# Rows of the first expert block: prompt rows gathered after tile 3, sample rows placed by products

**Trace summary.** One profiled execution on the slowest core, in us unless ns is written; L12 is line 12 of the kernel. 1 busy time (PEld: TensorE's weight loads), 2 busy tenths in 40 slices (PEclk: granted clock), 3 DMA queues, 4 the chain that ended last, 5 costly groups with the idle time before them and its releaser, 6 DMA issues.

```text
span 1479.0 us, 21078 instructions
## 1 busy us (share of the span) xinstructions
PE 1430.0 (97%) x6853; PEld 1166.6 (79%) x6853; DVE 1240.6 (84%) x1060; ACT 1040.3 (70%) x979; POOL 201.9 (14%) x270
## 2 busy tenths in 40 slices
PE   6999895999999999999999999999999999999997
PEld 6778684788888888888888888888888888888675
DVE  5347846999899899999999998989989989999876
ACT  5477513677777777777777777777777777777755
POOL 3200024211111111111111111111111111110000
PEclk9999997999999999999999999999999999999999
DMA  8113415899999999999999999999999999998641
GB/s 306 53 67 105 182 76 196 333 413 401 383 376 373 374 376 372 378 380 368 374 377 367 371 377 370 374 373 374 378 374 379 372 372 379 368 377 292 238 159 44
DMA packets 109065, 465.89 MB, mean 315 GB/s; under 512 B 19450, under 2 KB 25090, under 8 KB 76266
## 3 DMA queue, kind: packets, MB, share of 16 engines
q1 hardware_dynamic: 93978, 446.03, 79.8%
q0 software_dynamic: 14912, 18.94, 3.7%
q10 hardware_dynamic: 144, 0.52, 0.1%
HBM read 457.50 MB, written 24.96 MB: 326 GB/s over the span
## 4 chain that ended last, share of the span: by engine, by line
PE 91%; DVE 4%; ACT 2%; DMA 1%; issue 1%; DVEq 0%; ACTq 0%; SPq 0%; POOLq 0%
PE bank L2393 32%; PE bank L2396 16%; PE bank L2414 15%; PE bank L78 10%; PE bank L2419 8%; PE bank L2361 2%; PE bank L2372 2%; PE bank L90 1%; PE bank L2384 1%; PE bank L2088 1%; DMA w_slot<-in_w_dn 1%; PE bank L2298 1%; PE bank L2483 1%; DMA xg<-hn_rows,idx_in 0%; PE bank L2057 0%
## 5 line engine op out<-in xcount | busy, mean ns | idle before, releaser
L1715 DVE TENSOR_TENSOR pair_lo<-w_slot,pair_hi 128x2048 fp32r<-128x2048 f32 x384 | 870.4, 2288 | 100.3 <-ACT pair_hi L1223 100.2
L1223 ACT ACTIVATE pair_hi<-w_slot 128x2048 fp32r<-128x2048 f32 x384 | 737.3, 1922 | 237.2 <-PE bank L2396 168.2
L2393 PE MATMUL bank<-pair_hi,xg_hi 128*128 128x512 f32 x992 | 270.6, 395 | 1.8 <-issue 1.8
L2393 PE MATMUL bank<-pair_hi,xg_lo 128*128 128x512 f32 x992 | 266.6, 391 | 0.0
L2396 PE MATMUL bank<-pair_lo,xg_hi 128*128 128x512 f32 x992 | 265.8, 390 | 0.0
L2393 PEld LDWEIGHTS bank<-pair_hi,xg_hi 128*128 128x128 f32 x992 | 184.2, 188 | 46.8 <-issue 9.7
L2393 PEld LDWEIGHTS bank<-pair_hi,xg_lo 128*128 128x128 f32 x992 | 186.8, 188 | 39.6
L2396 PEld LDWEIGHTS bank<-pair_lo,xg_hi 128*128 128x128 f32 x992 | 186.5, 188 | 39.4
L2414 PE MATMUL bank<-pair_hi,aT_hi 128*128 128x512 f32 x496 | 135.6, 395 | 0.0
L2419 PE MATMUL bank<-pair_lo,aT_hi 128*128 128x512 f32 x496 | 132.8, 390 | 0.0
L2414 PE MATMUL bank<-pair_hi,aT_lo 128*128 128x512 f32 x496 | 132.6, 389 | 0.0
(11 more groups left out here) (364 smaller groups left out, 1500.6 us busy)
## 6 DMA issues: line engine op xcount, KB each, us to landing
w_slot<-in_w_gu SPq DMA_DIRECT2D x256, 1024.0 KB, 7.1
w_slot<-in_w_dn SPq DMA_DIRECT2D x128, 1024.0 KB, 7.1
raw<-in_w_in SPq DMA_DIRECT2D x3, 2048.0 KB, 14.8
y_in<-expert_rows SPq DMA_DIRECT2D x3, 2048.0 KB, 11.0
raw<-in_w_o SPq DMA_DIRECT2D x2, 2048.0 KB, 20.4
raw<-in_w_ple_gate SPq DMA_DIRECT2D x2, 2048.0 KB, 12.2
uq<-in_x_prompt SPq DMA_DIRECT2D x4, 512.0 KB, 8.3
x_rows<-in_x_prompt SPq DMA_DIRECT2D x4, 512.0 KB, 6.4
```

Source lines behind the costliest of these rows:

```text
L1223: nc.scalar.activation(pair_hi[pair(b, k)][:], w_slot[k + down][:], ACT.Copy).then_inc(hi_ready, 1)
L1715: mine(nc.vector.tensor_tensor(pair_lo[pair(b, k)][:], w_slot[k + down][:], pair_hi[pair(b, k)][:].bitcast(F32), ALU.subtract), lo_ready)
L2393: nc.tensor.matmul(bank[:, n, :], x[:, c, :], w_hi[:, n * CB:(n + 1) * CB], start=False, stop=False)
```

**Starting point.**

| what | value |
|---|---|
| median of 3 runs | 1481.04 us (1481.0 to 1481.45) |
| profiled execution, its own time | 1480.58 us |
| span in that profile | 1479.0 us |
| PE (TensorE matmul) busy | 1430.0 us, 97% of the span |
| DVE (VectorE) busy | 1240.6 us, 84% |
| ACT (ScalarE) busy | 1040.3 us, 70% |
| POOL (GpSimd) busy | 201.9 us, 14% |
| PE busy, 231 to 246 us | 8.58 of 15.00 us, granted clock 0.70 |
| PE busy, 246 to 257.1 us | 2.69 of 11.10 us, granted clock 0.50 |
| PE busy, 400 to 600 us | 200.00 of 200.00 us, granted clock 1.00 |

**Computes.**

```python
h = h + mix
h = h + moe(rmsnorm(h, g_moe))          # 520 rows x 1024
# moe:
logits = x @ w_router + b_router        # 32 experts
top_val, top_idx = lax.top_k(logits, 4)
gates = softmax(top_val)
# each expert: its rows in blocks of 128
hid = xb @ w_gu[e] + b_gu[e]            # 1024 -> 2048
y   = clamped_swiglu(hid) @ w_dn[e] + b_dn[e]
out[row] += y * gate
# then the per-layer embedding and the final norm
```

**Modification.**

- The sample tile's logits are taken from rows without the norm's scale and are multiplied by the scale (`h_rstd_at`) when the router's bias is added. The scaled sample rows (`hn_s`) come later.
- Block 0's list holds prompt rows alone and is ready once tile 3 is placed; the gather then fetches prompt rows only, before the bias transfers on GpSimd's queue.
- The sample rows of block 0 come by a product of `hn_s` with a one-hot matrix (`select_samples`), into the same banks in which the gathered rows are then turned, by products with the identity (`turn_x_first`).
- Block 0's rows are turned and split by halves of four chunks; the first products wait for the first half alone.
- On VectorE the slot arithmetic (`place_rows`) of tiles 3 and 4, the split of weight piece 1 and the gate values come later, the clearing of `xg` earlier.

The diff with its context cut:

```diff
@@ -474,7 +474,14 @@
     hn = [at(f"hn_{i}", [P, D], F32, MAIN + 2 * XT_B + TILES * 2 * CB * 4 + i * D * 4) for i in range(2)]
+    hn_s = at("hn_s", [NS, D], F32, SIDE + 12288)
     NB2 = OVER + 2
...
+    def normed(t):
+        return hn_s[:] if t == NT else hn[t % 2][:]
...
+    def to_turn(t):
+        return hn[1][0:NS, :] if t == NT else hn[t % 2][:]
@@ -520,7 +527,11 @@
         dve.wait_ge(logit_done, t + 1)
-        mine(nc.vector.tensor_tensor(logits[0:R, t, :], bank[0:R, 6, 0:E], b_r[0:R, :], ALU.add), logit_read)
+        if t < NT:
+            mine(nc.vector.tensor_tensor(logits[0:R, t, :], bank[0:R, 6, 0:E], b_r[0:R, :], ALU.add), logit_read)
+        else:
+            mine(nc.vector.scalar_tensor_tensor(logits[0:R, t, :], bank[0:R, 6, 0:E], h_rstd_at(t), b_r[0:R, :],
+                                                ALU.mult, ALU.add), logit_read)
         mine.settle()
@@ -548,10 +559,10 @@
                                      ALU.is_equal, ALU.mult), place_read)
-        if t == NT:
...
-            dve.wait_ge(count_done, 1)
-            mine(nc.vector.tensor_scalar(idx_in[:, 0:1], bank[:, 0, 0:1], float(NOWHERE), None, ALU.add), xg_clear)
...
+    def place_rows(mine, t):
+        R = ROWS[t]
+        mine.settle()
         mine(nc.vector.tensor_tensor(logits[0:R, t, :], slot_e[0:R, t, :], beyond[0:R, t, :], ALU.add))
@@ -600,6 +611,10 @@
+    first_turned, FIRST_TURNED = count_done, 3
+    first_hi, FIRST_HI, FIRST_HI_AT = hnT_ready, 1, TILES + 1
+    first_lo, FIRST_LO_AT = hn_ready, TILES + 2
@@ -755,8 +770,8 @@
                     sp.dma_start(x_res[NT], x_s).then_inc(x_res_landed[0], 16)
-                sp.wait_ge(hn_ready, t + 1)
-                sp.dma_start(rows_of(hn_rows, t), hn[t % 2][0:ROWS[t], :]).then_inc(hn_stored[t % 2], 16)
+                sp.wait_ge(hn_ready, t + 2 if t == NT else t + 1)
+                sp.dma_start(rows_of(hn_rows, t), normed(t)[0:ROWS[t], :]).then_inc(hn_stored[t % 2], 16)
             expert0(range(4, 8))
@@ -899,18 +914,16 @@
                 scatter(t, slot_i)
+            last_token, last_row = pool.to_reg(TOK - 1), pool.to_reg(TOPK * TOK - 1)
+            pool.wait_ge(xg_clear, 1)
+            for i in range(2):
+                pool.wait_ge(hn_stored[i], 16 * len(range(i, NT, 2)))
+            pool.wait_ge(xg_clear, 2)
+            pool.indirect_dma_start(xg[:], None, hn_rows[0:SEQ, :], bass.IndirectOffsetOnAxis(idx_in[:, 0:1], 0),
+                                    bounds_check=SEQ - 1, oob_is_err=False).then_inc(xg_landed, 16)
             pool.wait_ge(bias_clear, 1)
...
-            last_token, last_row = pool.to_reg(TOK - 1), pool.to_reg(TOPK * TOK - 1)
-            pool.wait_ge(xg_clear, 1)
-            for i in range(2):
-                pool.wait_ge(hn_stored[i], 16 * len(range(i, TILES, 2)))
-            pool.wait_ge(xg_clear, 2)
-            pool.indirect_dma_start(xg[:], None, hn_rows, bass.IndirectOffsetOnAxis(idx_in[:, 0:1], 0),
-                                    bounds_check=last_token, oob_is_err=False).then_inc(xg_landed, 16)
             for t in (NT - 1, NT):
@@ -926,6 +939,8 @@
+            pool.wait_ge(hn_stored[0], 16 * len(range(0, TILES, 2)))
@@ -1229,6 +1244,12 @@
+            def x_hi_first():
+                act.wait_ge(first_turned, FIRST_TURNED)
+                nc.scalar.activation(xg_hi[:, 0:4, :], bank[:, 4, :], ACT.Copy).then_inc(first_hi, FIRST_HI)
+                act.wait_ge(xg_turned, 1)
+                nc.scalar.activation(xg_hi[:, 4:8, :], bank[:, 5, :], ACT.Copy).then_inc(xg_hi_ready, 1)
@@ -1277,13 +1298,13 @@
             for i in range(2):
-                act.wait_ge(hn_stored[i], 16 * len(range(i, TILES, 2)))
+                act.wait_ge(hn_stored[i], 16 * len(range(i, NT, 2)))
             nc.scalar.activation(bias_sb[:].rearrange("p (n c) -> p n c", c=P), ident[:].unsqueeze(1).to_broadcast([P, CB // P, P]),
...
             hi(0, 2)
+            x_hi_first()
             hi(0, 3)
-            x_hi(0)
             act.wait_ge(extra_known, 1)
@@ -1674,8 +1695,24 @@
                 mine.settle()
-                mine(nc.vector.scalar_tensor_tensor(hn[t % 2][0:R, :], uq[0:R, t, :], h_rstd_at(t), gain_m[0:R, :],
-                                                    ALU.mult, ALU.mult), hn_ready)
+                if t < NT:
+                    mine(nc.vector.scalar_tensor_tensor(hn[t % 2][0:R, :], uq[0:R, t, :], h_rstd_at(t), gain_m[0:R, :],
+                                                        ALU.mult, ALU.mult), hn_ready)
...
+            def h_gained(t):
+                R = ROWS[t]
+                dve.wait_ge(hn_stored[1], 32)
+                dve.wait_ge(hnT_banked, t)
+                mine.settle()
+                mine(nc.vector.tensor_tensor(to_turn(t), uq[0:R, t, :], gain_m[0:R, :], ALU.mult), hn_ready)
...
+            def h_last():
+                mine.settle()
+                mine(nc.vector.tensor_scalar(hn_s[:], hn[1][0:NS, :], h_rstd_at(NT), None, ALU.mult), hn_ready)
...
+            def rows_of_first():
+                dve.wait_ge(count_done, 1)
+                mine(nc.vector.tensor_scalar(idx_in[:, 0:1], bank[:, 2, 0:1], float(NOWHERE), None, ALU.add), xg_clear)
@@ -1700,15 +1737,22 @@
                     place(dve, mine, t - 2)
+                    place_rows(mine, t - 2)
+                if t == NT:
+                    mine(nc.vector.memset(xg[:], 0.0), xg_clear)
                 h_add(t, 0)
...
-            mine(nc.vector.memset(xg[:], 0.0), xg_clear)
+            place(dve, mine, NT - 1)
+            h_gained(NT)
+            rows_of_first()
             h_norm(NT)
-            place(dve, mine, NT - 1)
+            h_last()
             choose(dve, mine, NT)
             place(dve, mine, NT)
+            place_rows(mine, NT - 1)
+            place_rows(mine, NT)
@@ -1732,7 +1776,12 @@
             lo(0, 0)
-            lo(0, 1)
...
+            def x_lo_first():
+                dve.wait_ge(first_hi, FIRST_HI_AT)
+                mine(nc.vector.tensor_tensor(xg_lo[:, 0:4, :], bank[:, 4, :], xg_hi[:, 0:4, :].bitcast(F32), ALU.subtract), first_lo)
+                dve.wait_ge(xg_hi_ready, 1)
+                mine(nc.vector.tensor_tensor(xg_lo[:, 4:8, :], bank[:, 5, :], xg_hi[:, 4:8, :].bitcast(F32), ALU.subtract), xg_lo_ready)
@@ -1838,18 +1887,19 @@
             mine(nc.vector.memset(ones_r[:].bitcast(F32), 1.0), ones_ready)
-            x_lo(0)
+            x_lo_first()
             dve.wait_ge(extra_known, 1)
             nb = blocks(dve)
+            lo(0, 1)
             lo(0, 2)
             lo(0, 3)
+            lo(0, 4)
             places_beyond(dve_steps.on(dve))
-            lo(0, 4)
+            lo(0, 5)
             owners(dve_steps.on(dve))
-            lo(0, 5)
-            gate_values(dve_steps.on(dve))
             lo(0, 6)
             lo(0, 7)
+            gate_values(dve_steps.on(dve))
             x_lo(1)
@@ -2284,7 +2334,7 @@
                     last = nc.tensor.transpose(bank[:, c // 4, (c % 4) * R:(c % 4 + 1) * R],
-                                               hn[t % 2][0:R, c * P:(c + 1) * P], ident[0:R, 0:R])
+                                               to_turn(t)[0:R, c * P:(c + 1) * P], ident[0:R, 0:R])
                 last.then_inc(hnT_banked, 1)
@@ -2311,14 +2361,29 @@
-            def first_rows(tiles):
-                for t in tiles:
-                    R = ROWS[t]
+            def first_rows():
+                pe.wait_ge(h_ready, 2 * NT + 1)
+                for t in range(NT):
                     pe.wait_ge(place_read, t + 1)
-                    last = nc.tensor.matmul(bank[:, 0, 0:1], in_first[0:R, t, :], token_from[0:R, t:t + 1],
-                                            start=t == 0, stop=t == NT)
-                if t == NT:
-                    last.then_inc(count_done, 1)
+                    last = nc.tensor.matmul(bank[:, 2, 0:1], in_first[:, t, :], token_from[:, t:t + 1],
+                                            start=t == 0, stop=t == NT - 1)
+                last.then_inc(count_done, 1)
...
+            def select_samples():
+                pe.wait_ge(place_read, TILES)
+                pe.wait_ge(hn_ready, TILES + 1)
+                for c in range(KC):
+                    nc.tensor.matmul(bank[:, 4 + c // 4, (c % 4) * P:(c % 4 + 1) * P], hn_s[:, c * P:(c + 1) * P],
+                                     in_first[0:NS, NT, :], start=c % 4 == 0, stop=False)
...
+            def turn_x_first():
+                pe.wait_ge(xg_landed, 16)
+                for c in range(KC):
+                    last = nc.tensor.matmul(bank[:, 4 + c // 4, (c % 4) * P:(c % 4 + 1) * P], xg[:, c * P:(c + 1) * P], ident[:],
+                                            start=False, stop=c % 4 == 3)
+                    if c == 3:
+                        last.then_inc(first_turned, 1)
+                last.then_inc(xg_turned, 1)
@@ -2344,12 +2409,12 @@
             positions(NT - 1)
+            first_rows()
             turn_h(NT)
```

(18 more changed lines are left out.)

**Forecast.** The prediction took block 0's start as what acts, with TensorE the limit in the unchanged stream behind it. A gain of 7 us, less perhaps half a microsecond for dearer turning, gave 1474.7 us, between 1471.5 and 1478.5.

**After the run.** Change in run time: +0.28%.

The kernel after took 1485.39 us (median of 20 runs, 1480.24 to 1491.92), the kernel before 1481.38 us (1478.54 to 1485.97). The ratio is 1.0028, with a 95% interval of 1.0019 to 1.0037: slower by some 4 us. The profiled execution of after took 1484.04 us, with a span of 1482.4 us.

What follows compares the result with a forecast made beforehand.

Steps and rivals of the forecast that it cites:

- The start of block 0: Chain to block 0's first product: gather issued near 238.5, landing 7 us earlier, first product near 250, 7 us gained.
- the turning by halves: Block 0's rows, landing to first product: halves take some 2 us more off the 4.5 us before.
- the gain survives as far as block 1: At block 1's rows: the 7 us gain must survive their arrival, forecast some 6 us earlier, almost enough.
- block 1's rows would come 6 us earlier: Block 1's gather: scatters begin near 244.1, not 246.76, and lose a 4.30 us hold, so rows land some 6 us earlier.
- a hold of 4.30 us: One of eight scatters before block 1's gather, held 4.30 us under block 0's gather; forecast to lose that hold.
- The slower way that the prediction named: Scatters behind slot arithmetic, beside weight loads, bring block 1's rows later; TensorE waits, clock falls: 1485 us; slower chance 0.05.

**Why the prediction was wrong.**

The forecast was 1474.7 us; 1485.39 us was measured. The main cause is an order of VectorE's work: the change put the gate values behind the splits of weight pieces 6 and 7, so that these two splits (4.48 us) lay over the moment at which GpSimd issues the gather of block 1's rows. That instruction took 3.86 us, against 1.07 us before, the gather 9.91 us against 4.6 us, and TensorE stood for 8.06 us waiting for the rows. With the gate values put back ahead of the two splits as the only edit (the loads of block 1's pieces 6 and 7 then also start some 3 us later), the instruction took 1.05 us, the gather 4.2 us and the kernel 1477.59 us, 0.33% (0.18 to 0.47%) faster than the kernel before, which took 1482.5 us beside it. So the order of that work is the cause; it acts by the held issue and by the loads that come earlier with the splits.

**The start of block 0: right in kind, 1.4 us short.** The gather of block 0 was issued at 238.58, as forecast near 238.5, and VectorE came free at 249.3, as forecast. But two terms were mis-sized. The gather took 8.7 us, not 7.08 or less; it ran beside 4 MB of weight loads issued from 238.94, and in six traced kernels with this order the same gather, issued in 1.05 or 1.06 us, took 8.2 to 8.7 us beside 2.3 to 2.5 MB, against 6.8 and 7.1 us beside 2.0 MB in the two built from the kernel before. And the turning by halves, which was to take 2 us off the time from landing to the first product, took off 0.5 us (4.2 us against 4.6): TensorE turns both halves, 3.71 us up to 251.07, before its first product, while the first half was split by 250.8. The first product came at 251.44, 5.64 us earlier than before, where 7 us were forecast.

**That the gain survives as far as block 1: right.** When block 1's rows are fetched with block 0's list, so that they wait for no scatter and no list (and are not block 1's), the kernel after takes 1474.69 us. The same edit leaves the kernel before at 1481.68 us. The weights, the splits and the stream behind them take the earlier start; the wait for block 1's rows alone costs 10.7 us of medians. The forecast of 1474.7 us is thus the time of a kernel without that wait; that the two agree to 0.1 us is chance, since the start gained 1.4 us less than forecast.

**That block 1's rows would come 6 us earlier: wrong, and this step decided it.** They landed at 280.54, 3.0 us later than before. The argument was that the scatters start 2.7 us earlier (at 244.1) and lose a hold of 4.30 us that one of them had "under block 0's gather". The scatters started 1.7 us earlier (245.04 against 246.76). The hold had another cause: it ended at 252.41, 0.87 us after two splits of VectorE that ran from 247.07 to 251.54. In the kernel after, a scatter issued at 247.74, when block 0's rows had landed, was held all the same, and ended at 250.00, 0.86 us after the split then running (246.87 + 2.27 = 249.14). So the eight scatters took as long as before, 15.1 us against 15.4 us. The list was read 0.9 us earlier, the gather was issued 2.3 us earlier, and then it was held itself. The prediction put nothing down for the gate values, which the change moves behind the two splits; it didn't ask what GpSimd would be doing under the splits that moved up.

**What the hold did to the transfers.** With the weight loads kept back until block 1's rows were there, the instruction was as long (4.31 us) and no byte moved for 5 us after the issue; then the rows came in 2.9 us. In the kernel after they needed 6.0 us, because the held gather had slid into the loads of block 1's pieces 6 and 7 and, from 276.24, of 4 MB for block 0's second product. Keeping those loads back gave 1481.21 us. Taken in this order, the held issue lengthened the gather by about 3 us (4.2 to 7.25 us) and the loads by 2.7 us more (to 9.91 us). The order of VectorE's work brought both, since the loads follow the splits: with the gate values ahead, 0.5 MB of weights moved during the gather, against 3.1 MB. The loads alone might have cost as much as both did: over all traces, gathers of blocks 0 to 3 that were issued in 1.5 us or less took 4.1 to 4.6 us beside 0.1 to 1.1 MB and 7.5 to 9.8 us beside 2.8 to 3.8 MB. No run removes the held issue and leaves the loads where they are, so how the cost divides between the two stays open.

**The late slot arithmetic: not the cause.** With tile 3's slots worked out earlier, the scatters began 1.9 us earlier and block 1's gather 1.0 us earlier, counted from block 0's gather. Its instruction ended at the same point, 0.93 us after the two splits, and the time was 1484.3 us, not to be told from the kernel after.

**The slower way that the prediction named, with 1485 us, is what came,** with late rows and a fallen clock: after the wait, turning and piece 7 took 5.9 us at a granted clock of 0.63, against 3.65 us at 1.00. Its cause was given as the late scatters and the weight loads. The loads had a part, but the scatters were 1.7 us early, and that the gather's own issue would be held was not foreseen, so that the number fits is in part luck. A chance of 0.05 was too small, since block 1's rows had stood in the trace of before with less than 1 us in hand, landing at 277.5 for a use at 278.18. A gain of 5.6 us in front of such a chain needs the chain to gain as much.

**What fits it.** The Trainium skill, page "SBUF — State Buffer", section "Who interferes with whom", says that a VectorE instruction with two SBUF inputs contends with a GpSimd instruction that reads SBUF; its section "Summary: rules for kernel authors" adds that the second to issue "**fully blocks** until the first finishes". The traces agree in part: the split has two SBUF inputs, the gather reads its indices from SBUF, and in three traces the gather's instruction ended 0.93 us after VectorE's second split. But it was issued under the first of the two and stayed held over the second. The section "Who interferes with whom" of the Trainium skill also reports that a tensor_tensor did not stall a transfer issued from GpSimd in its probe; for the indirect transfers of this kernel that does not hold (1.05 us without splits, 3.86 to 4.85 us under two of them). That it is the ports, and not another thing that the two engines share, no run here shows.

**What to carry to other kernels.**

Before work moves on VectorE, look at what GpSimd issues in the stretch where it lands: in these traces an indirect gather issued under a split of 128x2048 moved nothing before that split, or the next one right behind it, was over. When a start is made earlier, follow the next chain that has little slack, here the second block's row list, and ask whether it moves as far. Here it helped to have small operations on VectorE at the moment of a gather's issue, though they made TensorE wait 3.69 us for the split behind them.

**What the runs showed of the hardware.**

- GpSimd's instruction for an indirect transfer took mostly 0.9 to 1.1 us (up to 1.5 us) where it was issued with no split of 128x2048 running, and up to 4.85 us where VectorE ran such splits; under two splits it ended 0.93 us after the last one in three different kernels. It isn't always held to the last: in the kernel before, the gather of block 2's rows (lines below) was issued under the first of three splits in a row and ended at 288.00, 0.95 us after that first one (284.76 + 2.29 = 287.05). What lets it in between two splits, no run here shows.

```profile
284.76 2.29 DVE L1715 TENSOR_TENSOR pair_lo<-w_slot,pair_hi 128x2048 fp32r<-128x2048 f32 x1 [0.43 <-ACT pair_hi L1223]
285.00 3.00 POOL L937 DMA_INDIRECT xg<-hn_rows,idx_in  x1 [5.39 <-DMA idx_in<-slot_table]
```

- With all weight loads held, the transfers of the held gather began 5 us after its issue, and the rows were there 2.9 us after its instruction ended. Nothing moved in between, so the wait was for the issue and not for bandwidth.
- Gathers of 128 rows took longer beside many loads, with no held issue too. Issued in 1.5 us or less, they took 4.1 to 4.6 us beside 0.1 to 1.1 MB of weights (5 gathers) and 7.5 to 9.8 us beside 2.8 to 3.8 MB (13 gathers, with the queue of the weights busy for 90 to 95% of that time). A longer gather also has more loads beside it, so this alone is no proof; with the loads held back, the same gather took 7.25 us in place of 9.91.
- TensorE's first products of block 0 ran at a granted clock of 1.00 in the kernel after, following 5 us of nearly unbroken small products (4.79 of 5.00 us busy, clock 0.51), and at 0.50 in the kernel before, following 6.5 us of idleness (windows of both; columns: us, then busy us and instructions of PE, PEld, DVE, ACT and POOL, clock, DMA share, GB/s). The clock stands at 1.2 GHz in the rows of 0.50 and at 2.4 GHz in those of 1.00.

```profile
246.00:251.00 5.00, 4.79 (x22) 4.34 (x20) 3.84 (x8) 0.60 (x1) 4.08 (x4) 0.51 0.99 409
251.00:260.00 9.00, 9.00 (x42) 7.25 (x42) 8.00 (x5) 7.63 (x6) 7.78 (x5) 1.00 0.84 281
```

```profile
246.00:252.50 6.50, 0.00 (x0) 0.00 (x0) 5.54 (x9) 1.33 (x1) 5.81 (x3) 0.50 0.80 324
252.50:260.00 7.50, 5.59 (x19) 4.25 (x20) 4.31 (x4) 2.59 (x4) 5.98 (x5) 0.50 0.87 270
```
